# Attention scores as full-height matmuls against zero-padded queries, and the bias table spread by one transfer

### What is the reference?

```python
def block(args):
    i, qi = args                                   # 128 queries
    rel = qpos[:, None] - kpos[None, :]
    bias = rel_bias[_t5_bucket(rel)].transpose(2, 0, 1)
    sc = jnp.einsum('bqhcd,bkhcd->bhcqk', qi, k)   # d = 64, c = 0, 1
    sc = sc + bias[None, :, None]
    sc = jnp.where((rel >= 0)[None, None, None], sc, -jnp.inf)
    p = jax.nn.softmax(sc, axis=-1)
    a = p[:, :, 0] - lam * p[:, :, 1]
    return jnp.einsum('bhqk,bkhe->bqhe', a, v)
```

### What does the change do?

Each of the two queries gets a tile of 128 partitions, with zeros on the half that belongs to the other one. A score is then a product over all 128 partitions of the key tile, three matmuls in a row for c = 0 and three for c = 1, where before the two c were interleaved on 64 partitions each. The waits for free banks are made for each score. The zeros are written once by GpSimd when the first MLP has ended, and TensorE waits for them ahead of head 0. The bias rows of all heads go to their 128 copies in DRAM in one transfer straight from SBUF, ahead of the loop; the intermediate table is gone, and the first bias tile is loaded after the zeros are written.

```diff
-        scratch_rows = nc.dram_tensor("bias_rows_by_distance", (H, REL), F32, kind="Internal").ap()
         scratch = nc.dram_tensor("bias_by_distance", (H, P, REL), F32, kind="Internal").ap()
...
             pool.wait_ge(bias_rows_ready, 2)
-            pool.dma_start(scratch_rows, bias_rows[0:H, :]).then_inc(bias_stored, 16)
+            pool.dma_start(scratch, bias_rows[0:H, :].unsqueeze(1).to_broadcast([H, P, REL])).then_inc(bias_stored, 16)
             pool.wait_ge(bias_stored, 16)

-            def expand(h):
-
-                pool.dma_start(scratch[h], scratch_rows[h:h + 1, :].to_broadcast([P, REL])).then_inc(bias_spread, 16)
-
-            expand(0)
-
+            pool.wait_ge(w_used, U_HEAD)
+            for q in (q_hi, q_lo):
+                done(pool.memset(q[0][HD:P, :].bitcast(F32), 0.0))
+                done(pool.memset(q[1][0:HD, :].bitcast(F32), 0.0))
             for h in range(H):
                 if h:
                     pool.wait_ge(s_taken, 8 * h)
-                pool.wait_ge(bias_spread, 16 * (h + 1))
                 pool.dma_start(bias_tile, bass.AP(tensor=scratch.tensor, offset=h * P * REL + P - 1, ap=[[REL - 1, P], [1, S]]))\
                     .then_inc(t_landed, 16)
-                if h < H - 1:
-                    expand(h + 1)
                 split_low_halves(h, POOL_UNITS[1 + h])
...
-            def score_pair(i):
-
-                n, q = P * (i + 1), slice(i * P, (i + 1) * P)
-                b = 2 * (i % 2)
-                for w, m, first, last in ((q_hi, k_hi, True, False), (q_hi, k_lo, False, False), (q_lo, k_hi, False, True)):
-                    for c in range(2):
-                        r = slice(c * HD, (c + 1) * HD)
-                        done = pe.matmul(O[b + c][:, 0:n], w[c][r, q], m[r, 0:n], start=first, stop=last)
-                        if last:
-                            done.then_inc(s_done, 1)
-
             def scores(h, first):

                 pe.wait_ge(kq_low, 3 * h + 3)
                 if not first:
                     pe.wait_ge(at_low, 3 * h)
-                score_pair(0)
-                if not first:
-                    pe.wait_ge(o_copied, h)
-                score_pair(1)
-                turn(vf, I[2], vf_ready, h, v_turned)
-                if not first:
-                    turn(of, I[3], o_copied, h - 1, o_raw_turned)
-                for i in range(2, TT):
-                    pe.wait_ge(s_taken, 8 * h + 2 * i - 2)
-                    score_pair(i)
+                for j in range(2 * TT):
+                    i, c = j // 2, j % 2
+                    if j == 3 and not first:
+                        pe.wait_ge(o_copied, h)
+                    if j == 4:
+
+                        turn(vf, I[2], vf_ready, h, v_turned)
+                        if not first:
+                            turn(of, I[3], o_copied, h - 1, o_raw_turned)
+                    if j >= 4:
+                        pe.wait_ge(s_taken, 8 * h + j - 3)
+                    n, q = P * (i + 1), slice(i * P, (i + 1) * P)
+                    product(O[j % 4][:, 0:n], q_hi[c][:, q], q_lo[c][:, q], k_hi[:, 0:n], k_lo[:, 0:n], True, True).then_inc(s_done, 1)
...
             project(None, 1, 0, I[0], h_high_buf, h_low_buf, None, range(0, 4))
+            pe.wait_ge(const_steps, CONST_STEPS + 4)
```

More of the change, by code:

```diff
@@ L185, in build_program @@
         bias_stored = sem("bias_stored")
-        bias_spread = sem("bias_spread")
         t_landed = sem("t_landed")
@@ L280, in build_program @@
         y_added = sem("y_added")
+        CONST_STEPS = 3
         X_POOL = len(DVE_CHUNKS)
```

### What did one profiled run look like?

The page is one execution under the profiler, slowest core; times in us unless marked ns, Lnnn a source line. Parts: engine busy times, 40 slices in busy tenths (PEclk is TensorE's granted clock), DMA queues, the critical chain, the costliest instruction groups (busy, mean ns, idle before and its releaser), DMA issues.

```text
span 1009.1 us, 12484 instructions
## 1 busy us (share of the span) xinstructions
PE 990.1 (98%) x4663; PEld 816.4 (81%) x4663; DVE 517.5 (51%) x815; ACT 407.1 (40%) x586; POOL 58.3 (6%) x44
## 2 busy tenths in 40 slices
PE   8999999999999999899999999999999999999998
PEld 6888888888888887678888877888888888888886
DVE  5855422144442427888888885755441234444221
ACT  8643421223341315566666673534331113342110
POOL 2100000000000000222222230000000000000000
PEclk9999999999999999899999998999999999999999
DMA  7423223223323222232332222223323222423231
GB/s 241 121 84 108 100 85 124 84 83 91 117 83 119 91 62 63 66 90 84 85 86 86 73 83 84 84 84 91 116 84 123 87 84 87 121 83 105 83 105 42
DMA packets 82300, 95.15 MB, mean 94 GB/s; under 512 B 2690, under 2 KB 61107, under 8 KB 82267
## 3 DMA queue, kind: packets, MB, share of 16 engines
q1 hardware_dynamic: 80954, 89.95, 28.8%
q0 software_dynamic: 1312, 4.74, 1.6%
HBM read 92.56 MB, written 4.74 MB: 96 GB/s over the span
## 4 chain that ended last, share of the span: by engine, by line
PE 92%; DVE 4%; issue 1%; ACT 1%; DMA 1%; SPq 0%; DVEq 0%
PE bank L1087 29%; PE bank L1089 29%; PE bank L1088 29%; PE bank L1261 2%; PE bank L1271 1%; PE bank L1299 1%; PE bank L1216 1%; DMA work<-in_x_dram 1%; DVE work L914 1%; DVE neg_max L950 1%; DVE work L946 0%; PE bank L1185 0%; ACT work L635 0%; DVE a_low_buf L732 0%; DVE xT L830 0%
## 5 line engine op out<-in xcount | busy, mean ns | idle before, releaser
L723 DVE TENSOR_TENSOR w_low<-raw,w_high 128x2048 fp32r<-128x2048 f32 (+1 forms) x75 | 163.3, 2177 | 233.8 <-ACT w_high L463 233.7
L1087 PE MATMUL bank<-h_high_buf,w_high 128*128 128x512 f32 x640 | 252.9, 395 | 0.0
L1089 PE MATMUL bank<-h_high_buf,w_low 128*128 128x512 f32 x640 | 250.1, 391 | 0.0
L1088 PE MATMUL bank<-h_low_buf,w_high 128*128 128x512 f32 x640 | 249.9, 390 | 0.0
L463 ACT ACTIVATE w_high<-raw 128x2048 fp32r<-128x2048 f32 (+1 forms) x77 | 140.1, 1819 | 254.7 <-PE bank L1089 254.7
L1087 PE MATMUL bank<-a_high_buf,w_high 128*128 128x512 f32 x528 | 208.0, 394 | 4.1 <-DVE a_low_buf L732 4.0
L1089 PE MATMUL bank<-a_high_buf,w_low 128*128 128x512 f32 x528 | 206.6, 391 | 0.0
L1088 PE MATMUL bank<-a_low_buf,w_high 128*128 128x512 f32 x528 | 206.5, 391 | 0.0
L1087 PEld LDWEIGHTS bank<-h_high_buf,w_high 128*128 128x128 f32 x640 | 120.8, 189 | 27.4 <-issue 2.5
L1089 PEld LDWEIGHTS bank<-h_high_buf,w_low 128*128 128x128 f32 x640 | 120.6, 188 | 25.6
L1088 PEld LDWEIGHTS bank<-h_low_buf,w_high 128*128 128x128 f32 x640 | 120.8, 189 | 24.3
(11 more groups left out here) (133 smaller groups left out, 821.2 us busy)
## 6 DMA issues: line engine op xcount, KB each, us to landing
raw<-in_w_mlp_in_dram SPq DMA_DIRECT2D x32, 1024.0 KB, 5.5
raw<-in_w_mlp_out_dram SPq DMA_DIRECT2D x32, 1024.0 KB, 5.0
raw<-in_w_kv_dram SPq DMA_DIRECT2D x16, 512.0 KB, 4.0
raw<-in_w_q_dram SPq DMA_DIRECT2D x8, 512.0 KB, 5.3
raw<-in_w_o_dram SPq DMA_DIRECT2D x3, 1024.0 KB, 4.9
bias_by_distance<-bias_rows_by_distance POOLq DMA_DIRECT2D x8, 320.0 KB, 4.1
work<-in_x_dram SPq DMA_DIRECT2D x4, 512.0 KB, 5.1
work<-bias_by_distance POOLq DMA_DIRECT2D x8, 256.0 KB, 3.0
```

Of the source, the lines that this page charges most:

```text
L723: dve.tensor_tensor(w_low_buf[s][:, 0:cols], raw[s][:, 0:cols], f32(w_high_buf[s][:, 0:cols]), ALU.subtract)\
L1087: pe.matmul(acc, w_hi, m_hi, start=start, stop=False)
L1088: pe.matmul(acc, w_hi, m_lo, start=False, stop=False)
L1089: return pe.matmul(acc, w_lo, m_hi, start=False, stop=stop)
```

### What were the times without the change?

| | before |
|---|---|
| time, median of three runs | 1010.91 us (1010.25 to 1012.22) |
| time of the profiled execution | 1010.91 us, span 1009.1 us |
| TensorE matmuls busy | 990.1 us (98%) |
| VectorE / ScalarE / GpSimd busy | 517.5 / 407.1 / 58.3 us |
| chain that ended last | PE 92%, DVE 4%, issue 1%, ACT 1%, DMA 1% |
| granted TensorE clock, mean | 0.993 |
| bias row to DRAM, spread, tile in | 20 KB x1, 320 KB x8, 256 KB x8 |

### What was expected?

TensorE was taken to bound the kernel where the change acts. Heads summed as 6 x 0.6 + 1.0 + 0.2 = 4.8 us, with perhaps a few tenths for the bias: 1016.0 us forecast, range 1013.0 to 1018.5.

### Faster or slower?

New time over old: 1.0365, so slower.

The changed kernel takes 1048.05 us in the median (1047.06 to 1050.18, four runs) against 1011.57 us: ratio 1.0365, 95% interval 1.0344 to 1.0385. It is 36.5 us slower. In the profiled execution the span grew by 38.9 us, from 1009.1 to 1048.0 us; that execution of the changed kernel, 1049.96 us, lies 1.9 us above its median. TensorE's starts divide the growth as follows.

A forecast was written before the change was run, and what follows sets the result against it.

The forecast's parts named there:

- What bounds the kernel: Where the change acts, the attention stage, TensorE bounds: waits chain gives it 92% of the span; longer scores lengthen the end time.
- The bias transfer: Early first MLP, off the path: one 2.6 MB transfer, mostly absorbed by weight-load slack, might add a few tenths.
- Score matmuls: Score stage: full products add 0.73 us for larger pairs, 0.16 for smaller; net +0.6 us in an ordinary head.
- head 0: First head's scores: no wait for the last output's copy to lose, so about +1.0 us.
- the head that lost its wait for row_max: Score stage, one head: loses its 0.4 us wait for row_max, so +0.2 us.
- The rival: Score stage: removing 64-row mode switches and semaphore bubbles repays added streaming, about 1010.5 us; same 0.06, faster 0.04.
- what the changes between 64 and 128 rows give back: Score stage and transposes: no more changes between 64 and 128 rows, saving about 0.25 us a head.
- Zeros and the later first bias tile: Before head 0, off the path: four memsets and the later tile hide behind head 0's projections; no cost given.
- the forecast of about 5: Whole kernel: heads sum to 4.8 us, and the bias spreading might add a few tenths.

### Why was the prediction wrong?

**The main cause.** The change was 36.5 us slower because its one bias transfer reads eight neighbouring SBUF rows 128 times each. These rows give only 48.5 GB/s together, so 2.62 MB hold DMA engines for 54.1 us, and a weight load issued at 30.5 us, which has to share engines with it, lands at 83.5 us in place of some 36 us. TensorE stands still for 33.2 us. With that transfer alone put into the kernel before, it took 1043.54 us and waited 33.1 us; with the whole change kept, and the eight rows moved to partitions four apart, the transfer landed in 17.3 us, and the kernel took 1013.57 us and did not wait.

**What bounds the kernel: right before the change, but looked at in one place only.** The prediction took the attention stage as the place where the change acts, and TensorE as the bound there. There that held: in the changed kernel TensorE waits for nothing from the first score to the end of the last head's scores. The loss fell some 360 us earlier, where the change puts a transfer beside the weight loads of the first MLP.

**The bias transfer: the step that failed.** The prediction had it absorbed by slack in the weight loads, at a few tenths of a microsecond. It measured 33.2 us of waiting. Two things were missed. The prediction named the size of the transfer, 2.6 MB, but gave it no rate and no time: from the eight neighbouring rows of SBUF it took 54.1 us. With the rows copied to DRAM first, a transfer of the same shape from there landed in 19.1 us and the kernel took 1012.75 us without such a wait, so the step would have held for that source. And the slack of the weight loads was given no size, nor was it asked how a load fares beside the bias. A load is done only when its last packet is: half of this one moved by 36 us, then none for nine microseconds, and later weights and bias passed packet for packet, 178 of each from 52 to 70 us.

**Score matmuls: right, but for head 0.** The prediction added 0.6 us for an ordinary head, 1.0 for head 0 and 0.2 for one other head, 4.8 us in all, as 64-row pairs that ran at the same time became full products one after the other. From the first score to the end of the last head's scores the change added 4.6 us, and as much with the full-height scores alone, the bias spread head by head from DRAM as before. From the start of one head's scores to the next, head 0 took 0.67 us more, less than forecast, the head that lost its wait for row_max 0.19 us and the next five 0.59 to 0.63 us; the last head's scores took 0.75 us more. The rival, that removing the 64-row pairs would repay the added columns, falls with that. The estimate of what the changes between 64 and 128 rows give back, 0.25 us a head, was near too: the transposes alone went from 1.02 to 0.80 us.

**Zeros and the later first bias tile: right.** GpSimd writes the zeros from 422.1 to 424.3 us and issues the tile at 424.7 us; it lands in 2.9 us, and the first score starts at 452.3 us.

**From the stage to the kernel: smaller than the sum.** With the full-height scores alone the kernel took 1014.03 us against 1010.53 us. That is 3.5 us by the medians, and 2.6 us by the ratio of 1.0026; both are below the 4.6 us that the stage shows, and below the forecast of about 5. Part of the difference in the profiled executions stands behind the last head, where TensorE waits 3.3 or 3.4 us in each of them: before the change 13 matmuls after it ran at 0.43 us each, the lower clock, with the full-height scores alone none, and that stretch to the end was 411.9 - 408.9 = 3.0 us shorter. Nothing shows that the change causes this.

**The range.** 1013.0 to 1018.5 us contains the median of the full-height scores alone, 1014.03 us, and of the change with its rows four partitions apart, 1013.57 us. For the change as it was made it lacks one mechanism, and so was too narrow by 30 us.

**What stays open.** Nothing showed the engine of a single packet, so how the two queues share one engine is read from totals only, and why no weight packet moved from 36 to 44.9 us is not known. With eight groups of rows, or from DRAM, the transfer ran at 137 to 152 GB/s; what limits it there was not tried. Of the 35.3 us lost up to the first norm's transposes, about 2.2 us lie ahead of the wait. They arise ahead of the bias transfer: a weight load that is issued before it goes out at 20.0 us before and at 22.0 us after, and at 19.3 to 21.3 us in the other kernels measured. What moves it was not traced.

### What carries over to other kernels?

The time of a transfer that copies a few SBUF rows many times hung on the partitions that hold them here, at the same bytes: eight neighbouring rows gave 48.5 GB/s, the same rows four partitions apart 152 GB/s, and DRAM 137 GB/s. When a change moves a transfer to another time, look at what loads are in flight there, and ask in how many microseconds it lands on the engines that they share. That half of a load moves early does not help: it is as late as its last packet. Two matmuls of 64 rows stand under one start in the profile, and three such pairs of 512 columns took 0.95 us where a full-height product took 0.70 us, so zero-padding, which makes two full-height products of them, cost about 0.6 us a head here.

### What did the runs show of the hardware?

Two things were unexpected. Eight transfers of one SBUF row each moved less (27.4 GB/s) than one transfer of the eight rows (48.5 GB/s), though they kept the 16 engines busy for 88.9% of the time in place of 44.3%: a busy DMA share does not say that bytes are moving.

And the same wait of TensorE can cost a different number of slow matmuls. Behind the last head the kernel before starts again like this:

```profile
606.71 0.80 PE L1087 MATMUL bank<-a_high_buf,w_high 128*128 128x512 f32 x1 [3.37 <-DVE a_low_buf L732]
607.31 0.63 PE L1088 MATMUL bank<-a_low_buf,w_high 128*128 128x512 f32 x1
607.73 0.63 PE L1089 MATMUL bank<-a_high_buf,w_low 128*128 128x512 f32 x1
```

and the changed kernel like this:

```profile
647.12 0.50 PE L1081 MATMUL bank<-a_high_buf,w_high 128*128 128x512 f32 x1 [3.27 <-DVE a_low_buf L726]
...
648.39 0.59 PE L1083 MATMUL bank<-a_high_buf,w_low 128*128 128x512 f32 x1
648.77 0.63 PE L1081 MATMUL bank<-a_high_buf,w_high 128*128 128x512 f32 x1
```

Starts 0.43 us apart are those of the lower clock (granted 0.50 from 606.7 to 612.5 us in the kernel before), 0.23 us those of the higher (1.00 from 613 us on). The kernel before ran 13 matmuls at the lower one, the changed kernel 8 and the kernel with the full-height scores alone none, after waits of 3.4, 3.3 and 3.3 us. In one series of 19, runs of the kernel before spread from 1007.82 us at a mean granted clock of 0.997 to 1013.80 us at 0.990; differences of two or three microseconds in this kernel need many runs for that reason.
